# Changed order of ScalarE's and VectorE's work in the attention, and four input tiles moved to ScalarE's DMA queue

**Profiler page.** How to read it: one execution, slowest core, us unless ns; L and a number is a source line. 1 busy time by engine, 2 the same in 40 slices (tenths; PEclk the granted TensorE clock), 3 DMA queues, 4 the chain that set the end, 5 groups by cost and what they waited for, 6 DMA issues and landing times.

```text
span 963.7 us, 14912 instructions; the slowest of 8 cores (963.1 to 963.8 us)
## 1 busy us (share of the span) xinstructions
PE 953.1 (99%) x6096; PEld 905.4 (94%) x6096; DVE 629.3 (65%) x891; ACT 470.2 (49%) x771; POOL 15.8 (2%) x33
## 2 busy tenths in 40 slices
PE   9999999999999999999999999999999999999997
PEld 8899999999999999999999999999988899978885
DVE  5875676676887536764477445756643366789896
ACT  5612334344468412671157313763333455579985
POOL 0000000010000000000000000000000010000000
PEclk9999999999999999999999999999999999999999
DMA  8521112152222420232123321332174164298994
GB/s 262 175 66 44 53 58 63 51 154 84 66 67 66 132 86 24 88 120 79 45 66 114 106 66 45 88 111 87 45 218 137 50 191 151 78 319 285 339 321 163
DMA packets 32516, 114.74 MB, mean 119 GB/s; under 512 B 3920, under 2 KB 5072, under 8 KB 32320
## 3 DMA queue, kind: packets, MB, share of 16 engines
q1 hardware_dynamic: 29808, 103.30, 33.8%
q0 software_dynamic: 2496, 10.47, 3.8%
q10 hardware_dynamic: 144, 0.02, 0.0%
HBM read 113.25 MB, written 0.52 MB: 118 GB/s over the span
## 4 chain that ended last, share of the span: by engine, by line
PE 96%; DVE 2%; DMA 1%; ACT 1%; issue 0%; SPq 0%; DVEq 0%
PE PS L513 42%; PE PS L526 21%; PE PS L683 20%; PE PS L801 4%; PE PS L518 2%; PE PS L871 1%; PE PS L568 1%; DMA X<-x_in 1%; PE PS L858 1%; PE PS L843 0%; PE PS L595 0%; PE PS L592 0%; PE PS L581 0%; PE PS L551 0%; PE PS L922 0%
## 5 line engine op out<-in xcount | busy, mean ns | idle before, releaser
L995 ACT CAST W_hi<-raw 128x1024 fp32r<-128x1024 f32 x83 | 86.7, 1046 | 137.5 <-PE PS L513 109.6
L513 PE MATMUL PS<-A_lo,W_hi 128*128 128x320 f32 x640 | 145.9, 309 | 0.0
L513 PE MATMUL PS<-A_hi,W_hi 128*128 128x320 f32 x640 | 145.9, 309 | 0.0
L513 PE MATMUL PS<-A_hi,W_lo 128*128 128x320 f32 x640 | 145.7, 309 | 0.0
L1343 DVE TENSOR_TENSOR W_lo<-raw,W_hi 128x1024 fp32r<-128x1024 f32 x83 | 101.2, 1219 | 30.3 <-ACT W_hi L995 29.2
L513 PEld LDWEIGHTS PS<-A_hi,W_lo 128*128 128x128 f32 x640 | 107.1, 188 | 0.0
L513 PEld LDWEIGHTS PS<-A_lo,W_hi 128*128 128x128 f32 x640 | 107.0, 188 | 0.0
L513 PEld LDWEIGHTS PS<-A_hi,W_hi 128*128 128x128 f32 x640 | 106.9, 188 | 0.0
L1692 DVE TENSOR_TENSOR M<-PS,R 128x640 f32<-128x640 f32 x32 | 26.4, 825 | 97.3 <-PE PS L513 97.3
L683 PE MATMUL PS<-G_lo,W_hi 128*128 128x320 f32 x256 | 79.0, 309 | 0.0
L683 PE MATMUL PS<-G_hi,W_lo 128*128 128x320 f32 x256 | 78.9, 308 | 0.0
(11 more groups left out here) (296 smaller groups left out, 2015.3 us busy)
## 6 DMA issues: line engine op xcount, KB each, us to landing
raw<-weights SPq DMA_DIRECT2D x129, 512.0 KB, 4.1
X<-weights SPq DMA_DIRECT2D x24, 512.0 KB, 11.1
in_g<-weights SPq DMA_DIRECT2D x16, 512.0 KB, 11.1
spare<-weights SPq DMA_DIRECT2D x9, 512.0 KB, 11.8
M<-weights SPq DMA_DIRECT2D x9, 512.0 KB, 11.6
M<-bias_in POOLq DMA_DIRECT2D x13, 320.0 KB, 9.1
X<-x_in SPq DMA_DIRECT2D x8, 320.0 KB, 9.4
X<-x_in POOLq DMA_DIRECT2D x8, 320.0 KB, 9.1
```

The source lines that it names most:

```text
L513: last = pe.matmul(PS[:, pair_of(c) + half, 0:width], w[:, P * k:P * (k + 1)], x[:, k, first + width * half:first + width * (half + 1)], s ...
L995: act.copy(w_part(u, 0), landed_at(u)).then_inc(w_hi, 1)
```

**Timings so far.**

| | us |
|---|---|
| median of 2 runs | 1022.29 (965.84 and 1078.75) |
| the profiled execution | 965.69 |
| its span, slowest of 8 cores | 963.8 (all cores 963.1 to 963.8, granted clock 0.998 or 0.999) |
| TensorE busy in the span of 963.7 us that the page shows | 953.1 |
| TensorE busy in 780 to 800 us / 800 to 840 / 840 to 858 | 19.55 / 40.00 / 16.29 |
| TensorE busy in 7 to 30 us (DMA engines 0.90 busy) | 22.06 of 23.00 |

**Computes.**

```python
def chunk_attention(h, w_qkv, rel_bias, w_out):
    q, k, v = jnp.split(h @ w_qkv, 3, axis=-1)
    q = q.reshape(B, S, ATT_HEADS, ATT_HEAD_DIM) * (ATT_HEAD_DIM ** -0.5)   # 16 heads of 64
    ...
    def one_chunk(c):                      # a chunk of 64 tokens and the 8 chunks before it
        s = jnp.einsum('bnhd,bjhd->bhnj', q_c, k_b) + bias
        s = jnp.where(valid, s, NEG_INF)
        pr = jax.nn.softmax(s, axis=-1)
        return jnp.einsum('bhnj,bjhd->bnhd', pr, v_b)
    ...
    return o @ w_out

def reference(x, ...):
    for layer in range(2):
        h = rms_norm(x, mix_norm[layer])
        if layer % 2 == 0:
            x = x + retention_pool_mixer(h, ...)
        else:
            x = x + chunk_attention(h, c_w_qkv[i], c_rel_bias[i], c_w_out[i])
        x = x + squared_relu_mlp(rms_norm(x, ffn_norm[layer]), w_ffn_in[layer], w_ffn_out[layer])
    return rms_norm(x, final_norm)
```

**Modification.** At the start, XP tiles 0 to 3 are issued by ScalarE, tile 0 ahead of the gains and 1 to 3 behind them; SyncE keeps XP tiles 4 to 7, all X tiles and the weights. In the attention `share(g)` takes the reciprocal of 2 columns and then spreads it by a copy to 128 x 128, in place of one reciprocal of 128 x 128, and stands ahead of the pair's `biased` operations. The keys of pair 1 are split ahead of the first two `biased` and of one weight split. For the last pairs `outputs_hi(6)` and `outputs_lo(6)` stand one pair earlier, and one weight split on ScalarE stands behind `keep_share`.

```diff
--- before.py
+++ after.py
@@ -456,7 +456,8 @@
             for k in range(KT):
                 if k == 0:
                     sp.dma_start(raw[:, 0, 0:BANK], weights[0, :, 0:BANK]).then_inc(first_landed, 16)
-                sp.dma_start(XP[:, k, :], x_in[k, :, 0:PRE]).then_inc(xp_landed[k], 16)
+                if k >= KT // 2:
+                    sp.dma_start(XP[:, k, :], x_in[k, :, 0:PRE]).then_inc(xp_landed[k], 16)
                 sp.dma_start(X[:, k, :], x_in[k, :, PRE:S]).then_inc(x_landed[k], 16)
                 if k == 0:
                     sp.dma_start(raw[:, 0, BANK:D], weights[0, :, BANK:D]).then_inc(raw_landed[0], 16)
@@ -1012,7 +1013,10 @@
                 return gains[:, KT * v + k:KT * v + k + 1]
 
 
+            act.dma_start(XP[:, 0, :], x_in[0, :, 0:PRE]).then_inc(xp_landed[0], 16)
             act.dma_start(gains[:, :], gains_in).then_inc(gains_landed, 16)
+            for k in range(1, KT // 2):
+                act.dma_start(XP[:, k, :], x_in[k, :, 0:PRE]).then_inc(xp_landed[k], 16)
             act.wait_ge(const_set, 1)
             act.activation(stat[:, 5:6], eps[:, 0:1], ACT.Square)
             act.wait_ge(gains_landed, 16)
@@ -1258,14 +1262,16 @@
 
                     i = U_OUT1 + 2 + 3 * (g + 3 - PAIRS)
                     copy_probs(2 * g)
-                    outputs_hi(g - 1)
                     if g + 1 < PAIRS:
+                        outputs_hi(g - 1)
                         exp(2 * g + 2)
-                        split(i)
                         copy_probs(2 * g + 1)
                         keep_share(g)
+                        split(i)
                         exp(2 * g + 3)
                         split(i + 1)
+                        if g == PAIRS - 2:
+                            outputs_hi(g)
                         split(i + 2)
                     else:
                         split(i)
@@ -1763,9 +1769,10 @@
             def share(g):
 
                 dve.wait_ge(exp_done, 2 * g + 2)
-                sums = row[:, 16 + 2 * g:18 + 2 * g].rearrange("p (a o) -> p a o", o=1)
-                dve.reciprocal(share_cols.rearrange("p (a n) -> p a n", a=2),
-                               sums.to_broadcast([P, 2, DH])).then_inc(share_ready, 1)
+                part = row[:, 32 + 2 * g:34 + 2 * g]
+                link(dve.reciprocal(part, row[:, 16 + 2 * g:18 + 2 * g]))
+                dve.tensor_copy(share_cols.rearrange("p (a n) -> p a n", a=2),
+                                part.rearrange("p (a o) -> p a o", o=1).to_broadcast([P, 2, DH])).then_inc(share_ready, 1)
 
             def outputs_lo(g):
                 dve.wait_ge(at_hi, g + 1)
@@ -1775,18 +1782,18 @@
             split(U_K1B + 2)
             queries_lo(1)
             keys_in(1)
-            split(U_K1B + 3)
+            keys_split(1)
             biased(0)
             biased(1)
-            keys_split(1)
+            split(U_K1B + 3)
             keys_in(2)
             for g in range(PAIRS):
+                share(g)
                 for n in (2 * g + 2, 2 * g + 3):
                     if n < 2 * PAIRS:
                         if n >= 4:
                             dve.wait_ge(pt_done, n - 3)
                         biased(n)
-                share(g)
                 if g + 2 < PAIRS:
                     keys_split(g + 2)
                 if g + 3 < PAIRS:
@@ -1794,7 +1801,7 @@
 
                 if g + 1 == PAIRS:
                     split(U_IN1 - 1)
-                if g:
+                if 0 < g < PAIRS - 1:
                     outputs_lo(g - 1)
                 if g + 2 == PAIRS:
                     split(U_OUT1 + 4)
@@ -1805,6 +1812,8 @@
                 output(g)
                 if PAIRS - 3 <= g < PAIRS - 1:
                     split(U_OUT1 + {5: 3, 6: 6}[g])
+                if g == PAIRS - 2:
+                    outputs_lo(g)
             outputs_lo(PAIRS - 1)
 
             def residual(half):
```

**Forecast.** The prediction took TensorE to bound the kernel, busy for 953.1 of 963.7 us. Its terms, 0.7 + 0.4 + 0.5 + 0.5 = 2.1 us off 965.7, gave 963.6 us, 8 times in 10 between 961.8 and 965.9 us.

**After the run.** The edit hardly moved the run time (+0.19%).

| | kernel before | kernel after |
|---|---|---|
| median of the runs | 965.84 us | 967.82 us |
| ratio to the kernel before, 95% interval | | 1.0019 [1.0013, 1.0025] |
| the profiled execution | 965.69 us | 968.12 us |
| its span, slowest core | 963.8 us | 966.3 us |
| spans of its 8 cores | 963.1 to 963.8 us | 961.8 to 962.0 us on four, 964.6 to 966.3 us on four |

The change costs 0.19%, 1.8 us. Half of the cores got quicker by 1.2 to 1.8 us and half slower by 1.5 to 2.6 us, and the slowest core is the metric. In some executions, of the kernel before too, some cores run at a lower mean clock and take up to 12% longer; the ratios leave these out, and each compares with the kernel before on the same chip.

The account below looks back on a forecast made before the run.

Parts of the forecast that it names:

- What bounds the kernel: Whole kernel: TensorE bounds it, busy for 953.1 of 963.7 us, and the change gives it no matmul more or less.
- only its idle time can move: TensorE, whole kernel: only its idle time can change, 10.6 us in all; four waits, together 3.0 us, are within reach.
- The attention, counted at 1.6 us: Three TensorE waits in the attention, of 1.0, 0.7 and 0.5 us; gains counted as 0.5, 0.7 and 0.4 us.
- The transpose of the shares: Attention: its 0.7 us wait for the 0.95 us reciprocal goes whole, with two columns inverted ahead of the biased operations.
- The wait of 0.5 us for pair 1's low keys: Attention, pair 1: the wait goes, since VectorE splits the keys ahead of other work; 0.4 us counted.
- The wait of 1.0 us for the low part of pair 6's output: Last pairs: blamed on pair 6's rounding standing behind a copy for pair 7; 0.5 of the 1.0 us counted.
- the give-back that was foretold as 0.5: Last pairs: ScalarE's weight split ends about 1 us later, delaying the next transpose's copy; only 0.5 of 1.0 us counted.
- The start, counted as 0.5 us gained: Start: earlier XP issue moves ScalarE's wait by up to 0.4 us; 0.5 counted for G_lo's 0.8 us wait and first start.
- The rival of the prediction, crowding by XP tiles 1 to 3: Start: they crowd out first X tile and weights, TensorE waits 2 us more; ends near 966.6 us; no separate chance given.

**Why the prediction was wrong: the start was counted as a small gain.**

The prediction took 2.1 us off 965.7 us and gave 963.6 us. The kernel takes 967.8 us, a ratio of 1.0019 [1.0013, 1.0025]. The main cause, outright: at the start ScalarE now issues its 16 KB of gains behind the first 192 KB tile of x. They land as late as 8.2 us, and no tile of x can be rounded without them. On the four cores that became slower TensorE waits 1.95 to 3.75 us before its first product, and behind that idle time the granted clock stands at 0.50, for some 6 us on the slowest core and some 3 us on the three others. With the gains put first again and all else of the change kept, the ratio falls from 1.0019 to 0.9999 [0.9989, 1.0010]. That is 0.20% of the 0.36 to 0.42% that the new fetches cost; the rest stays with the gains first.

- **What bounds the kernel: right.** TensorE is busy for 954.4 of 966.3 us. But one sentence was too narrow, that only its idle time can move: at a lower clock the same products take longer and count as busy. On core 0, 14 products from 9.73 to 15.79 us take 6.06 us; at the later pace of 0.233 us each they would take 3.26. That is 2.8 us lost with TensorE shown as busy all the time, and only the granted clock, or the number of products in a stretch, shows it.
- **The attention, counted at 1.6 us: right in sum and nearly in its terms.** With the new order of the attention alone the ratio is 0.9983 [0.9973, 0.9992], which is 1.6 us. The transpose of the shares waits 0.2 us in place of 0.7 (counted as gone): the reciprocal of two columns took 0.15 us and the spreading copy 0.23, in place of 0.95. The wait of 0.5 us for pair 1's low keys is gone entirely (0.4 counted). The wait of 1.0 us for the low part of pair 6's output is gone, and 0.3 us came back as a wait for the copy of the probabilities, the give-back that was foretold as 0.5. The prediction had the reason for that 1.0 us only in part. It named ScalarE's rounding, held up by a copy for pair 7. In the kernel before that rounding was done at 855.87 us, and the low part began only at 857.58: on VectorE a reciprocal and a weight split stood in between (core 1). The change shortens that reciprocal and takes the low part ahead of pair 7's work.

```profile
855.57 0.30 ACT L1236 CAST AT_hi<-M 128x128 fp32r<-128x128 f32 x1
...
855.63 0.94 DVE L1767 RECIPROCAL M<-row 128x128 f32<-128x128 f32 x1
...
856.50 1.16 DVE L1343 TENSOR_TENSOR in_g_lo<-in_g,in_g_hi 128x1024 fp32r<-128x1024 f32 x1
...
857.58 0.28 DVE L1772 TENSOR_TENSOR AT_lo<-M,AT_hi 128x128 fp32r<-128x128 f32 x1
```

- **The start, counted as 0.5 us gained: the step that failed, in sign and size.** The new fetches alone cost 0.42% [0.29, 0.55], 4.1 us of 965.85. The prediction read that ScalarE waited for the first tile until 5.01 us, and reckoned only with an earlier issue of that tile. It left out that the first rounding needs two transfers, the tile and the gains, and that the diff moves the gains from first to second place. In the trace before, the gains end no wait at all, so no row named them. They were landed by then (3.8 us from issue on one core) and became the last to land (7.0 us on the same core). On that core the first rounding went from 5.73 to 8.23 us.
- **The clock: not foreseen.** Of the eight cores in the profiled execution, the four whose first product came at 7.6 to 7.9 us kept a clock of 1.00 and ended at 961.8 to 962.0 us, quicker than any core before. The four at 8.8 to 9.7 us fell to 0.50 for 3 to 6 us and ended at 964.6 to 966.3 us. With 22 warm-up products in place of 14, which kept TensorE busy over most of the gap and changed no fetch, the ratio is 0.9998 [0.9989, 1.0006] in place of 1.0019. A core of that kernel that began at 9.47 us reached the second stage at 53.59 us, and one of the changed kernel that began at 9.73 us at 56.58 us. In the kernel before, the slowest of the late cores had begun at 7.23 us and reached that stage at 52.21 us. So without the fall the late start costs about 1.4 us, and with it 4.4: some two thirds of the loss on that core goes through the clock. This share and that of the gains' place are the same loss, seen from its two ends, and don't add. The Trainium skill, in "TensorE: Matmul & The Clock Gate", section "HAM oscillation — how this bites in real kernels", says that a wait for DMA in front of TensorE can throw it back to the cold clock, which the next products then pay for. The trace agrees: 0.50 in 10 to 14 us of core 0.
- **Why a later start costs less than its length.** On core 0 the first product came 2.50 us later and 2.8 us went to the clock, together 5.3 us, but the second stage begins only 56.58 - 52.21 = 4.37 us later. Of the other 0.9 us, 0.3 are a wait for the first tile of the 640 tokens that the kernel before had, and that a later start finds already served. The rest is made up by products that follow each other slightly closer; why they do is not shown.
- **The rival of the prediction, crowding by XP tiles 1 to 3, named 966.6 us: near in time, wrong as the main cause, right as a second one.** With tile 0 alone in ScalarE's queue the gains still ended the wait on every core, at 6.1 to 7.9 us. But crowding is there. It begins with tile 0 itself, not only with tiles 1 to 3. The first 256 KB of weights went out at 0.74 us in SyncE's queue in every kernel. Where tile 0 went out beside them at that instant, with tiles 1 to 3 behind it or without, VectorE could start on those weights at 4.6 to 6.6 us; where it went out later, at 3.5 to 5.4 us. With tile 0 back in SyncE's queue and only tiles 1 to 3 in ScalarE's, X tile 0 was rounded from 9.2 us on in place of 6.6 to 7.9, TensorE waited 2.0 us for it on a core, and the ratio was 1.0000 [0.9991, 1.0010]. With the gains first and all four tiles behind them it was 0.9999. Either way the attention's 0.17% is paid away again; of the fetches that were tried, only the old ones keep it. The Trainium skill, in "DMA: Bandwidth & Descriptors", section "Issuing engines are not separate DMA queues", says that transfers from all issuing engines run on the same 16 DMA engines and interleave, so that a second issuer only saves issue time. The trace agrees: the first tile goes out at 0.74 in place of 1.18 us, 0.44 us of issue time, and what shares the engines with it lands later. With the gains ahead of it, that tile goes out at 1.18 us from either queue; from ScalarE's the first rounding waited for it until 6.2 to 7.8 us, where it began at 5.0 to 6.2 us before.
- **What stays open.** The 0.16% between the gains put first (0.9999) and the old fetches (0.9983) comes from two sorts of chip, and the intervals nearly touch. That crowding makes it is argued from the landing times, not isolated by a run of its own. Nor is it settled how much of the gains' lateness comes from the 192 KB ahead of them in their queue, and how much from the crowding that slows the weights too. Part of it is still the clock: with the gains first, the slowest core of each of the six executions had a mean clock of 0.996 or 0.997 and ended at 964.0 to 964.8 us, and all cores at 0.998 or above ended by 963.4 us. The changed kernel measured 1.0019 twice, beside the kernel before on other occasions, but it was not run beside the gains first or the longer warm-up; those differences go through the ratio to the kernel before.

**What to carry to other kernels.**

Before a transfer is moved ahead of another in a queue, list every transfer that the first instruction waits for, not only the one that the trace names: a small one that was long landed can become the last. Look at the granted clock of every stretch behind a new idle gap, on every core, since the busy share hides a halved clock and the slowest core sets the time. Where a start can't be made earlier, warm-up products that reach up to it are cheap: eight more took the ratio from 1.0019 to 0.9998 here. They aren't free: on one core (core 0) the warm-up ran right up to the first product at 8.62 us, though its tile was ready at about 8.0 us, an estimate from its rounding at 6.51 us and the 1.5 us from there to the first product on the cores that waited.

**What the runs showed of the hardware.**

- A transfer of 16 KB took 3.8 us to land as the first in its queue, and 7.0 us as the second behind one of 192 KB, with a second queue feeding the same DMA engines (core 0 in both; over the eight cores 3.0 to 4.8 and 4.9 to 7.0 us).
- The fall of the clock isn't told by the length of the idle time alone. A gap of 1.95 us was followed by 0.50 on one core (first product at 8.82 us), and one of 3.26 us was not on another (first product at 9.29 us, the new fetches alone), nor one of 3.30 us (9.41 us, tile 0 alone on ScalarE). The lateness of the first product went with it better, though these two are exceptions to that too.
- Neighbouring cores share the trouble unevenly. In 31 executions of the changed kernel the spans of two neighbours (cores 0 and 1, 2 and 3, and so on) differed by over 1 us in 122 of 124 pairs; the medians of the quicker and the slower were 961.8 and 964.6 us. Paired the other way (cores 1 and 2, 3 and 4, and so on) it was 78 of 124. In 18 executions of the kernel before, it was 5 of 72 pairs, with medians of 963.1 and 963.5 us. Which of two neighbours is late changes from run to run; what decides it was not tried.
